# Attention: issuing the next head's projections tile by tile between the matmuls of the running items

**Profile.** The page is one execution under the profiler, slowest core; times in us unless marked ns, Lnnn a source line. Parts: engine busy times, 40 slices in busy tenths (PEclk is TensorE's granted clock), DMA queues, the critical chain, the costliest instruction groups (busy, mean ns, idle before and its releaser), DMA issues.

```text
span 2829.8 us, 47053 instructions
## 1 busy us (share of the span) xinstructions
PE 2645.4 (93%) x18040; PEld 2417.1 (85%) x18040; DVE 1442.4 (51%) x2236; ACT 800.5 (28%) x1460; POOL 826.6 (29%) x335
## 2 busy tenths in 40 slices
PE   8999999999989899999889999999999898999996
PEld 7679888877988799999777798888779787999995
DVE  4661364354464754245656614633554647453366
ACT  4342112234324311111223421122343243111112
POOL 3113222311333143344321132232113232344342
PEclk9999998999999999999999999989999999999998
DMA  4102112222222122222221121122222231222222
GB/s 142 38 23 86 60 47 77 76 75 70 83 71 90 41 83 83 84 83 84 68 77 31 31 90 56 47 84 72 73 71 81 64 94 53 83 84 88 82 83 85
DMA packets 65655, 204.87 MB, mean 72 GB/s; under 512 B 7920, under 2 KB 15984, under 8 KB 65328
## 3 DMA queue, kind: packets, MB, share of 16 engines
q10 hardware_dynamic: 47808, 174.08, 20.2%
q1 hardware_dynamic: 17648, 28.04, 3.0%
HBM read 191.07 MB, written 11.03 MB: 71 GB/s over the span
## 4 chain that ended last, share of the span: by engine, by line
PE 82%; DVE 9%; DVEq 5%; issue 2%; ACT 1%; DMA 0%; SPq 0%; ACTq 0%
PE job L356 65%; PE outp L410 4%; PE scores L385 4%; DVE rstd L1012 3%; PE turn L399 2%; PE job L365 2%; DVEq L1039 2%; PE scores L286 1%; PE scores L388 1%; DVE arena L1003 1%; DVEq L1075 1%; DVE rstd L1020 1%; DVEq L991 1%; DVE x L1040 1%; DVEq L1018 0%
## 5 line engine op out<-in xcount | busy, mean ns | idle before, releaser
L356 PE MATMUL job<-arena,w_hi 128*128 128x288 f32 (+1 forms) x9984 | 1774.2, 299 | 29.9 <-DVE arena L977 8.5
L356 PEld LDWEIGHTS job<-arena,w_hi 128*128 128x128 f32 x9984 | 1491.0, 191 | 52.5 <-issue 20.7
L629 POOL TENSOR_TENSOR w_lo<-raw,w_hi 128x1024 fp32r<-128x1024 f32 x331 | 826.4, 2497 | 1972.3 <-ACT w_hi L648 1972.3
L356 PE MATMUL job<-arena,w_lo 128*128 128x288 f32 (+2 forms) x4992 | 1085.5, 297 | 0.0
L356 PEld LDWEIGHTS job<-arena,w_lo 128*128 128x128 f32 (+1 forms) x4992 | 815.3, 190 | 0.0
L648 ACT ACTIVATE w_hi<-raw 128x1024 fp32r<-128x1024 f32 x331 | 349.7, 1057 | 1086.5 <-PE job L356 899.7
L986 DVE TENSOR_TENSOR tmp<-job,rstd 128x576 f32<-128x576 f32 x70 | 53.0, 758 | 328.1 <-PE job L356 323.6
L410 PEld LDWEIGHTS outp<-probT,v 128*64 128x64 f32 (+2 forms) x992 | 107.5, 145 | 95.7 <-ACT probT L741 46.2
L410 PE MATMUL outp<-probT,v 128*64 128x128 f32 (+2 forms) x992 | 155.4, 284 | 27.5 <-DVE arena L1083 18.4
L286 PE MATMUL scores<-q,const 128*128 128x288 f32 (+1 forms) x296 | 100.0, 476 | 68.2 <-ACT q L709 58.7
L385 PE MATMUL scores<-k,q 128*128 128x256 f32 (+10 forms) x400 | 151.0, 461 | 12.7 <-DVE k L1379 4.4
(11 more groups left out here) (150 smaller groups left out, 1794.1 us busy)
## 6 DMA issues: line engine op xcount, KB each, us to landing
raw<-in_w ACTq DMA_DIRECT2D x332, 512.0 KB, 3.6
bias<-in_bias SPq DMA_DIRECT2D x16, 256.0 KB, 3.4
x<-in_x SPq DMA_DIRECT2D x4, 576.0 KB, 9.1
cs<-in_rope SPq DMA_DIRECT2D x4, 576.0 KB, 4.5
out_o_bandk<-k SPq DMA_DIRECT2D x8, 288.0 KB, 4.3
out_o_bandv<-tmp SPq DMA_DIRECT2D x8, 288.0 KB, 4.6
out_y<-x SPq DMA_DIRECT2D x1, 2304.0 KB, 6.9
bias<-in_mem SPq DMA_DIRECT2D x8, 256.0 KB, 3.6
```

The costliest lines, as they stand in the source:

```text
L356: mm = pe.matmul(ps[0:m, po:po + nn], w[:, s, c:c + m], x[:, k, so:so + nn], start=(k == 0 and w is WHI and x is hl[0]), stop=(k == kt - 1 ...
L629: nc.gpsimd.tensor_tensor(WLO[:, u % RING, :], RAWS[:, u % RAW, :], WHI[:, u % RING, :].bitcast(F32), ALU.subtract).then_inc(lo_done, 1)
```

**Timings so far.**

| what | before |
| --- | --- |
| time, median of 3 runs (lowest to highest) | 2842.84 us (2836.05 to 2852.88) |
| span of the profiled execution, first to last instruction | 2829.8 us |
| its mean granted TensorE clock | 0.965 of full speed |
| TensorE matmul busy | 2645.4 us (93%) |
| TensorE weight load busy | 2417.1 us (85%) |
| VectorE busy | 1442.4 us (51%) |
| ScalarE busy | 800.5 us (28%) |
| TensorE's share of the chain that ended last | 82% |

**Computes.**

```python
def mla_core(q_nope, q_pe, k_nope, k_pe, v, mask):
    s = (jnp.einsum('bqhd,bkhd->bhqk', q_nope, k_nope)
         + jnp.einsum('bqhd,bkd->bhqk', q_pe, k_pe)).astype(jnp.float32) * MLA_SCALE
    if mask is not None:
        s = jnp.where(mask, s, NEG_INF)
    p = jax.nn.softmax(s, axis=-1).astype(v.dtype)
    return jnp.einsum('bhqk,bkhd->bqhd', p, v)

def band_core(q, k, v, bias, valid):
    s = jnp.einsum('bqhd,bkhd->bhqk', q, k).astype(jnp.float32) * (BAND_HD ** -0.5) + bias[None]
    ...
    p = jax.nn.softmax(s, axis=-1).astype(v.dtype)
    return jnp.einsum('bhqk,bkhd->bqhd', p, v)

# in trunk_layer
    q_a = jnp.einsum('bsr,rhd->bshd', rms_norm(zq, P['g_mla_q'][l]), P['w_mla_uq'][l])
    kv = jnp.einsum('bkr,rhd->bkhd', ckv_all, P['w_mla_ukv'][l])
    q_c, k_c, v_c = heads(cq, BAND_HEADS), heads(ck, BAND_HEADS), heads(cv, BAND_HEADS)
```

**Modification.** The projection function becomes a generator that yields after each contraction tile. The two attentions get a new loop, in which each step of the program has three gaps: behind the scores, behind the weighing and behind the turn. A table (FEED_MLA, FEED_BAND) says which gap issues the next piece of which head or pair: nine pieces for a head of the latent attention (two for keys and values, two for those of the cached rows, three for queries, the rotation, the turning of the values), 24 projection pieces and the turning for a pair of the band. The plan of VectorE and ScalarE stays as it was for the latent attention; for the band its steps move from items 1, 3, 5, 7 to 2, 5, 7, 7. The memory attention keeps the old loop.

```diff
@@ -124,7 +100,21 @@
 
 
 PLAN_MLA = plan(MLA_HEADS, NQ, (-1, 0, 1, 2))
-PLAN_BAND = plan(BAND_HEADS // 2, 2 * NQ, (1, 3, 5, 7))
+PLAN_BAND = plan(BAND_HEADS // 2, 2 * NQ, (2, 5, 7, 7))
+
+
+
+def feed(groups, per_group, places):
+
+    at = {}
+    for g in range(1, groups):
+        for off, gap in places:
+            at.setdefault(((g - 1) * per_group + off, gap), []).append(g)
+    return at
+
+
+FEED_MLA = feed(MLA_HEADS, NQ, [(-2, 0), (-2, 1), (-2, 2), (-1, 0), (-1, 1), (-1, 2), (0, 0), (1, 2), (2, 2)])
+FEED_BAND = feed(BAND_HEADS // 2, 2 * NQ, [(i // 3, i % 3) for i in range(3 * KT)] + [(7, 2)])
 PLAN_MEM = plan(MEM_HEADS, NQ, (0, 1, 2, 0))
 MEM_FIRST = 3
 PLAN_MEM[-1] = PLAN_MEM[-1][MEM_FIRST:] + [(1, 0)]
@@ -336,14 +326,21 @@
                         mm = pe.matmul(scores_ps[:, po:po + nn], ONES, SQ[:, 1, so:so + nn], start=False, stop=True)
                     mm.then_inc(sq_used, 1)
 
-                def project(s, kt, hl, at_col=0, step=P, m=P, pieces=HALVES, each_ready=0, stats=False,
-                            each_evicted=False):
+                def project(*args, **kw):
+
+                    for _ in project_by_k(*args, **kw):
+                        pass
+
+                def project_by_k(s, kt, hl, at_col=0, step=P, m=P, pieces=HALVES, each_ready=0, stats=False,
+                                 each_evicted=False):
 
 
 
 
                     ps = slot()
                     for k in range(kt):
+                        if k:
+                            yield
                         if stats:
                             stat(k, kt)
                         if each_ready and k % each_ready == 0:
@@ -411,6 +408,44 @@
                                        probT[0:w, j * P:(j + 1) * P], start=(j == 0), stop=(j == len(kts) - 1))
                     mm.then_inc(out_done, 1)
 
+                def attend_fed(heads, pieces, places, begun=0):
+
+
+
+                    flat = [(h, i) for h in heads for i in range(NQ)]
+                    base = n["item"]
+                    per_group = len(flat) // (1 + max(g for gs in places.values() for g in gs))
+                    for _ in pieces(0):
+                        pass
+                    groups = {g: pieces(g) for gs in places.values() for g in gs}
+
+                    def fill(j, gap):
+                        for g in places.get((j, gap), ()):
+                            next(groups[g], None)
+
+                    for j in (-2, -1):
+                        for gap in range(3):
+                            fill(j, gap)
+                    evicted(but=begun)
+                    for h, i in flat[:2]:
+                        scores(i, h)
+                    for j in range(len(flat) + 1):
+                        if j + 2 < len(flat):
+                            if (j + 2) % per_group == 0:
+
+                                evicted(but=1)
+                                values_job = n["job"]
+                            scores(flat[j + 2][1], flat[j + 2][0])
+                        fill(j, 0)
+                        if j > 1 and (j - 1) % per_group == 0:
+                            pe.wait_ge(job_free, l * JOBS + values_job + 2)
+                        if j:
+                            weigh(base + j - 1, flat[j - 1][1], flat[j - 1][0])
+                        fill(j, 1)
+                        if j < len(flat):
+                            turn(base + j, flat[j][1], flat[j][0])
+                        fill(j, 2)
+
                 def attend(heads, steps, when):
 
 
@@ -467,33 +502,29 @@
                 for i in range(1, QR):
                     project(unit(), KT, U_HL)
 
-                def steps_mla(h):
-                    s = []
-
-                    def keys_values():
-                        if h == 0:
-                            wait_ready()
-                        s.append(unit())
-                        project(s[0], CR, CKV_HL, at_col=QR * QK)
-                        project(s[0], CR, CKV_HL, at_col=QR * QK, pieces=[(0, PAST, NT)])
-
-                    def queries():
-                        if h == 0:
-                            for k in range(QR):
-                                stat(k, QR)
-                            wait_ready()
-                        project(s[0], QR, ZQ_HL, step=QK, m=QK)
-
-                    def rotate():
-                        evicted()
-                        plain(cst("rot_pe", 0, QK, 0, QK), Q[0:QK, h % 2], m=QK)
-
-                    return [keys_values, queries, rotate,
-                            lambda: turn_values(V_TOKENS + [(NT, P, 4), (NT + P, P, 5), (SEQ, DEC, 6)], but=2)]
+                def pieces_mla(h):
+
+                    if h == 0:
+                        wait_ready()
+                    s = unit()
+                    yield from project_by_k(s, CR, CKV_HL, at_col=QR * QK)
+                    yield
+                    yield from project_by_k(s, CR, CKV_HL, at_col=QR * QK, pieces=[(0, PAST, NT)])
+                    yield
+                    if h == 0:
+                        for k in range(QR):
+                            stat(k, QR)
+                        wait_ready()
+                    yield from project_by_k(s, QR, ZQ_HL, step=QK, m=QK)
+                    yield
+                    evicted()
+                    plain(cst("rot_pe", 0, QK, 0, QK), Q[0:QK, h % 2], m=QK)
+                    yield
+                    turn_values(V_TOKENS + [(NT, P, 4), (NT + P, P, 5), (SEQ, DEC, 6)], but=2)
 
                 heads = [dict(q=h % 2, k=h % 2, rows=(0, QK), mask=True, tiles=Q_TILES, vs=h % 2,
                               v=(0, MLA_V, (h % 2) * MLA_V)) for h in range(MLA_HEADS)]
-                attend(heads, steps_mla, PLAN_MLA)
+                attend_fed(heads, pieces_mla, FEED_MLA, begun=1)
                 branch(last_output_split)
 
 
@@ -549,17 +580,17 @@
                 branch(wait_ready, ahead=1)
 
 
-                def steps_band(p):
-                    def values():
-                        turn_values(V_TOKENS + [(SEQ, DEC, 6)])
-                        pe.wait_ge(kv_loaded[p % 2], (l * 4 + p // 2 + 1) * 32)
-
-                    return [lambda: project(unit(), KT, U_HL)] * 3 + [values]
+                def pieces_band(p):
+                    for _ in range(3):
+                        yield from project_by_k(unit(), KT, U_HL)
+                        yield
+                    turn_values(V_TOKENS + [(SEQ, DEC, 6)])
+                    pe.wait_ge(kv_loaded[p % 2], (l * 4 + p // 2 + 1) * 32)
 
                 heads = [dict(q=h // 2 % 2, k=h // 2 % 2, rows=((h % 2) * 64, (h % 2) * 64 + 64), mask=False,
                               tiles=Q_TILES, vs=h // 2 % 2, v=((h % 2) * 64, (h % 2) * 64 + 64, (h % 2) * 64))
                          for h in range(BAND_HEADS)]
-                attend(heads, steps_band, PLAN_BAND)
+                attend_fed(heads, pieces_band, FEED_BAND)
 
                 def memory_stats(e2):
                     for k in (2 * e2, 2 * e2 + 1):
```

**After the run.** Run time went up by 2.0%.

| what | before | after |
| --- | --- | --- |
| time, median of 4 runs (lowest to highest) | 2844.77 us (2836.05 to 2852.88) | 2899.75 us (2895.35 to 2906.31) |
| ratio, 95% interval | | 1.0201 (1.0175 to 1.0227) |
| span of the profiled execution | 2829.8 us | 2904.5 us |
| its mean granted TensorE clock | 0.965 | 0.953 |

The kernel became 2.0% slower. The profiled execution of after is the slowest of its four runs (2906.31 us), and that of before was quicker than its four runs (its span is 2829.8 us, a time lies some 2 us above its span, and the lowest time is 2836.05).

The account below looks back on a forecast made before the run. TensorE was taken as the limit where the change acts, with little idle time to fill. The terms summed as 2843 + 32 - 4 + 5 - 4 - 1 = 2871 us; the forecast was 2868 us, 2840 to 2890.

Parts of the forecast that it names:

- a new wait of TensorE: Latent attention: first query piece waits for VectorE's eviction of the key job, about 2.7 us, six heads, two layers: +32 us.
- the later pieces: Latent attention: pieces after the first query piece save what was idle in this stage, about -4 us.
- Edges between pieces and small matmuls: Changes between projection pieces and small matmuls on TensorE, taken as -1 us in sum.
- value transposes: Band attention: transposes right behind the last value piece wait for its eviction, 0.76 us; three pairs, two layers: +5 us.
- other waits: Band attention: filled waits, like one of 0.50 us, return about -4 us.
- The other side: Pieces hide small matmuls' start, 0.1 us at about 350 insertions: -35 us, VectorE runs ahead, about 2825 us; faster 0.13.

**Why the direction was right and the size half of what came.**

The change made the kernel 2.0% slower (2844.77 to 2899.75 us). The forecast was 2868 us (its sum gave 2871), slower, from a new wait of TensorE; the wait came, but the forecast left out what the wait does to TensorE's clock. The direction was no luck: it rested on the wait that the runs show to be the cause.

**The main cause: a query piece issued too early for two projection slots.** A projection may begin when the job two before it is evicted. The first query piece of the latent head being projected was issued right behind the weighing of the running head's fourth item, and VectorE, whose order was not changed, reaches the key job only after it has split that weighing's output and normalised the first item of the head that runs next. TensorE stood still 2.4 to 2.8 us for each of six heads in two layers. With the three query pieces put back behind the first turn of the head that runs next, and all else as changed, the kernel took 2854.51 us, 0.27% above the kernel before instead of 2.01%: 1.74%, about 49 us, hang on this one place. With no projection of that attention divided, but the queries early, it took 2894.11 us, still 1.78% above. So the place makes the loss, not the division.

**The wait was sized rightly.** The forecast took it from the old trace, 1.20 us of VectorE's chain and 1.42 us of copies, 32 us in all. The idle time of the stage grew by 15.7 us in each layer, 31.4 us.

**The step that failed: idle time was counted as if the matmuls behind it ran as before.** No term stood for the clock. In the profiled execution the granted clock of the latent attention fell from 0.97 to 0.89 and 0.83: after a wait of 2.69 us TensorE ran 19.4 us on end at 0.50 (1.2 instead of 2.4 GHz), and four matmuls of a piece took 1.27 us instead of 0.77. With three useless matmuls (2.42 us) put into each wait the clock was back at 0.97 in both layers, and the kernel took 2882.46 us, 1.07% above the kernel before, although it did more. By the ratios the clock is worth 2.01 less 1.07%, about 27 us, with an uncertainty of half a per cent either way from that kernel's four runs alone; by the medians it is 17 us. The same waits don't always cost that: with the projections whole and the queries early the clock fell only to 0.96 and 0.93, and of the 47 us by which the two stages grew 39 were idle time. The Trainium skill, "TensorE: Matmul & The Clock Gate", Part 1, says that the throttled state is the default and that activity releases it; the runs with the wait empty and filled agree.

**Two small terms were wrong, one of them in its sign.** The forecast had the later pieces save 4 us of what was idle in the latent attention: there was hardly anything to save. The stage was idle 2.4 us a layer before, and beside the new wait it is idle 2.4 us after; only ahead of its first scores TensorE waits less, 0.2 and 0.8 us instead of 1.5 and 1.3. Edges between pieces and small matmuls were to return 1 us: dividing costs. With four of a head's seven pieces divided and no wait, the stage had 3.3 us more busy time in each layer at the same clock (133.5 against 130.2 us). With the waits filled, and so the clock at 0.97 as before the change, it had 148.4 us, of which 6 times 2.42 are the filling: 133.9. Two query pieces of the first new head, about 1.7 us, run ahead of this window, so all pieces cost some 5.3 us a layer. The traces thus divide the 71 us that the stage lost in the profiled execution into 31 for the wait, 11 for the edges less 3 for the pieces that run ahead of it, and 32, what is left, for the clock. That execution was the slowest of four; over all runs the loss is 55 us, and the filled waits put the clock's part at 17 to 27.

**In the band the waits went about as forecast, and it hardly counts.** Its value transposes waited 5.5 us more for the eviction (5 forecast), other waits fell by 8.5 us (4 forecast), and the divided pieces added 5.3 us of busy time a layer (144.7 against 139.4), for which the forecast had no term but the one for the edges. Alone, this half of the change took 2846.57 us against 2846.92, ratio 0.9995 (0.9974 to 1.0016).

**The other side.** The way to a faster kernel was that the pieces hide the start of the small matmuls, 0.1 us at each of about 350 insertions. The tables place fewer, 276 pieces in the two layers, and no run shows such a saving. Where the trace was read, the opposite happened. In the timeline of the kernel with the three query pieces put back, the mask matmuls, a key piece between them and the weighing, and the weighing itself:

```profile
119.02 0.48 PE L385 MATMUL scores<-const 1*128 1x128 f32 x2
119.44 0.79 PE L353 MATMUL job<-arena,w_hi 128*128 128x288 f32 x4
120.07 0.42 PE L353 MATMUL job<-arena,w_lo 128*128 128x288 f32 x2
120.42 0.87 PE L407 MATMUL outp<-probT,v 128*64 128x128 f32 x6
```

From the mask to the next matmul it is still 0.42 us, as when the weighing followed at once (0.41 in the kernel before, 118.96 to 119.37); and from the piece to the weighing it is 0.98 us, where in a whole projection of the kernel before the next piece follows after 0.79 to 0.87. The piece hides nothing and brings an edge of its own, 0.1 to 0.2 us here.

What stays open: why a wait of 2.69 us dropped the clock in one head and not in another of the same execution, why the clock fell less where the projections were whole, and how much of the 55 us is the clock's (17 to 27 us by the filled waits, with only four runs of that kernel).

**What to carry to other kernels.**

Before work is moved earlier on one engine, look up when its buffer comes free on the engine that empties it: with two slots and an engine that empties them in order, a piece that overtakes that engine's other duties waits for all of them, and dividing the work finer didn't help here. Where the windows of a stage show TensorE already 98% busy, as here, pieces have next to nothing to fill, and edges cost time. A repeated idle time of a few us on TensorE can cost more than its length: check the granted clock of the stretch behind it.

**What the runs showed of the hardware.**

Waits of 2.4 to 2.8 us, 20 to 29 us apart, took the mean granted clock of a stage from 0.97 to 0.89 in one layer and 0.83 in the other, and in the profiled execution that cost about as much as the waits themselves (32 and 31 us). Waits of the same length, among projections that were left whole, took it to 0.96 and 0.93 only. Matmuls on constants, with results that nobody reads, gave it back (0.97), and with 72 more TensorE instructions the kernel was faster by 0.9% by the ratios, 0.6% by the medians.
